# A hybrid trunk layer on eight cores: first blocks issued together, x by token groups, the mixer's loop turned

## The diff under test

It has four parts. The constants that were thirteen-odd small tensors become one, `cols`, and the larger ones are loaded behind x. The first four modulation blocks get slots of their own and are issued at once, with the first head's block behind them; x groups 1 and 2 wait for that block, and x is stored by token groups, in DRAM and on chip. The first norm is applied in two steps: VectorE multiplies x by the reciprocal norm in place, then scale and shift are applied by VectorE (5 of 8 feature blocks) and ScalarE (3). The list is turned: gates of head `nx` are projected ahead of and between the scores of head `hh`, whose outputs (`po`) and final states (`end`) move to the end of a turn; the scan's decay columns `ein`, `eout` and `mcol` get two copies.

```diff
-    order += [("ada", 0), ("rms", 0, 0), ("ada", 1), ("ada", 2), ("rms", 0, 1), ("ada", 3), ("mod", 0, 0), ("rms", 0, 2),
-              ("mod", 0, 1), ("pf", 0, 0), ("mod", 0, 2), ("pf", 0, 1), ("pf", 0, 2), ("gl", 0)]
-    order += [("pq", 0, tg) for tg in range(3)]
+    order += [("rms", 0, 0), ("xn", 0), ("ada", 0), ("ada", 1), ("ada", 2), ("ada", 3), ("mod", 0, 0), ("pf", 0, 0), ("pq", 0, 0)]
+    order += [("rms", 0, 1), ("xn", 1), ("mod", 0, 1), ("pf", 0, 1), ("pq", 0, 1)]
+    order += [("rms", 0, 2), ("xn", 2), ("mod", 0, 2), ("pf", 0, 2), ("gl", 0), ("pq", 0, 2)]
     order += [("gs", 0, 0), ("gs", 0, 1), ("v", 0), ("v", 1), ("v", 2), ("ge", 0, 0), ("v", 3), ("v", 4), ("v", 5), ("ge", 0, 1),
-              ("v", 6), ("v", 7), ("v", 8), ("v", 9), ("zog", 0), ("zog", 1), ("tr", 0, 0, 0), ("tr", 0, 0, 1)]
-    order += [("sc", 0, tg, 0) for tg in range(3)]
-    order += [("zog", 2), ("tr", 0, 1, 0), ("tr", 0, 1, 1)]
-    order += [("sc", 0, tg, 1) for tg in range(3)]
-    order += [("zog", 3), ("ada", 4)]
+              ("v", 6), ("v", 7), ("v", 8), ("v", 9), ("zog", 0), ("zog", 1), ("zog", 2), ("zog", 3)]
...
     for hh in range(3):
         nx = hh + 1
...
-        order += [("u", hh, 0, 0), ("u", hh, 0, 1), ("st", hh, 0)] + on[1] + [("pf", nx, 0)]
-        if hh == 2:
-            order.append(("ada", 5))
-        order += [("u", hh, 1, 0), ("u", hh, 1, 1), ("st", hh, 1)] + on[2] + [("pf", nx, 1)]
-        order += [("u", hh, 2, 0), ("u", hh, 2, 1), ("st", hh, 2), ("pf", nx, 2)]
-        order += [("gl", nx), ("end", hh)] + [("pq", nx, tg) for tg in range(3)]
-        order += [("gs", nx, 0), ("gs", nx, 1), ("po", hh, 0), ("po", hh, 1), ("ge", nx, 0), ("po", hh, 2), ("nm", hh, 0)]
-        order += zp[3 * hh:3 * hh + 2] + [("ge", nx, 1), zp[3 * hh + 2], ("nm", hh, 1)]
-        if hh == 2:
-            order.append(("ada", 6))
-        order += [("tr", nx, 0, 0), ("tr", nx, 0, 1)] + [("sc", nx, tg, 0) for tg in range(3)]
-        order += [("tr", nx, 1, 0), ("tr", nx, 1, 1)] + [("sc", nx, tg, 1) for tg in range(3)]
-        order += [("on", hh, 0), ("nm", hh, 2)]
+        order += [("pf", nx, 0), ("tr", hh, 0, 0), ("tr", hh, 0, 1)] + [("sc", hh, tg, 0) for tg in range(3)]
+        order += [("tr", hh, 1, 0), ("tr", hh, 1, 1)] + ada[hh] + [("pf", nx, 1)] + [("sc", hh, tg, 1) for tg in range(3)]
+        order += [("u", hh, 0, 0), ("u", hh, 0, 1), ("st", hh, 0), ("pf", nx, 2), ("gl", nx)] + nm[0] + [("pq", nx, 0)]
+        order += [("u", hh, 1, 0), ("u", hh, 1, 1), ("st", hh, 1), ("gs", nx, 0)] + nm[1] + nm[2]
+        order += [("pq", nx, 1), ("pq", nx, 2), ("u", hh, 2, 0), ("u", hh, 2, 1), ("st", hh, 2)] + on[0]
+        order += [("gs", nx, 1), ("ge", nx, 0)] + on[1] + zp[3 * hh:3 * hh + 3] + on[2] + [("ge", nx, 1)]
+        order += [("po", hh, 0), ("po", hh, 1), ("po", hh, 2), ("end", hh)]
...
+    order += [zp[9], ("ada", 6), ("tr", 3, 0, 0), ("tr", 3, 0, 1)] + [("sc", 3, tg, 0) for tg in range(3)]
+    order += [("nm", 2, 0), ("nm", 2, 1), ("tr", 3, 1, 0), ("tr", 3, 1, 1), ("nm", 2, 2), ("mg", 0, 0)]
+    order += [("sc", 3, tg, 1) for tg in range(3)]
+    order += [("u", 3, 0, 0), ("u", 3, 0, 1), ("st", 3, 0), ("on", 2, 0)] + p1[0] + [("u", 3, 1, 0), ("u", 3, 1, 1),
+              ("st", 3, 1), ("on", 2, 1), ("mg", 0, 1), ("u", 3, 2, 0), ("u", 3, 2, 1), ("st", 3, 2), ("on", 2, 2)]
+    order += p2[0] + p1[1] + [("mg", 0, 2)] + p2[1] + [("ada", 7), ("ada", 8), ("end", 3)]
+    order += [("po", 3, 0), ("po", 3, 1), ("nm", 3, 0), ("po", 3, 2), ("nm", 3, 1), ("on", 3, 0)] + p1[2]
...
         for b in range(4):
-            add_block(("ada", b), w_ada_d[b], b % 2)
+            add_block(("ada", b), w_ada_d[b], 10 + b)
...
+                elif kind == "xn":
+                    tg = it[1]
+                    t0, n, g = TGS[tg]
+                    dve.wait_ge(d_x[tg], 32)
+                    dve.wait_ge(a_rs, 2 * (tg + 1))
+                    for hf in range(2):
+                        xh = xT[tg][:, 4 * hf:4 * hf + 4, :]
+                        dve.tensor_tensor(xh, xh, rstd[:, t0:t0 + n].unsqueeze(1).broadcast_to([128, 4, n]),
+                                          ALU.mult).then_inc(v_xn, 1)
+                elif kind == "mod" and it[1] == 0:
...
+                    for kc in range(DVE_KC):
+                        dve.tensor_scalar(hT[:, kc, t0:t0 + n], xT[tg][:, kc, :], G1[:, kc, g:g + 1],
+                                          modT[:, kc, g:g + 1], ALU.mult, ALU.add).then_inc(v_h, 1)
...
-            load_block(0)
-            load_block(1)
+            for b in range(4):
+                load_block(wb_of[("ada", b)])
+            load_block(wb_of[("h", 0)])
+            pool.wait_ge(d_x[1], 32)
+            load_block(wb_of["v"])
+            pool.dma_start(out=pwb[:], in_=poolw_d.rearrange("g c d -> c g d")).then_inc(d_pw, 16)
...
+            sp.dma_start(out=cols[:], in_=cols_d).then_inc(d_cols, 16)
             x_load(0)
-            for tns, src in small:
-                sp.dma_start(out=tns[:], in_=src).then_inc(d_small, 16)
-            sp.dma_start(out=pw32[:], in_=poolw_d.rearrange("g c d -> c g d")).then_inc(d_small, 16)
+            sp.wait_ge(d_w[wslot[wb_of[("h", 0)]]], 16)
             x_load(1)
             x_load(2)
+            for tns, src in late_consts:
+                sp.dma_start(out=tns[:], in_=src).then_inc(d_late, 16)
```

More of the change, by code:

```diff
@@ L121, in plan @@
     p2 = [[("p2", g, tg) for tg in range(3)] for g in range(4)]
+    ada = [[("ada", 4)], [], [("ada", 5)]]
     for hh in range(3):
@@ L140, in plan @@
-    order += [("mg", 0, 1)] + p2[1] + [("ada", 7), ("mg", 0, 2), ("ada", 8), ("end", 3), ("po", 3, 0), ("po", 3, 1), ("nm", 3, 0),
-                                      ("po", 3, 2), ("nm", 3, 1), ("on", 3, 0)] + p1[2]
+        nm = [[("nm", hh - 1, tg)] if hh >= 1 else [] for tg in range(3)]
+        order += [("pf", nx, 0), ("tr", hh, 0, 0), ("tr", hh, 0, 1)] + [("sc", hh, tg, 0) for tg in range(3)]
+        order += [("tr", hh, 1, 0), ("tr", hh, 1, 1)] + ada[hh] + [("pf", nx, 1)] + [("sc", hh, tg, 1) for tg in range(3)]
@@ L213, in din @@
         return nc.dram_tensor(name, list(shape), dt, kind="ExternalInput").ap()
-    x_d = din("x", [128, KC, T])
-    cT_d = din("cT", [128, 16])
+    x_d = din("x", [128, KC * T])
+    cols_d = din("cols", [128, 132])
     s0_d = din("s0", [128, 4, 2, 128])
-    fneg_d = din("fneg", [128, 2, NT])
     poolM_d = din("poolM", [128, POOL_COLS], BF16)
@@ L261, in alloc @@
             return at(name, shape, dt, where)
-        xT = alloc("xT", [128, KC, T], F32)
+        xT = [alloc("xT%d" % tg, [128, KC, n], F32) for tg, (_, n, _) in enumerate(TGS)]
         sct = at("sct", [128, 2, T], BF16, 0)
@@ L277, in build_nc @@
         kn = alloc("kn", [128, T + HALF], BF16)
-        cT = alloc("cT", [128, 16], F32)
+        cols = alloc("cols", [128, 132], F32)
+        cT, badaT, g1c, g2c, fgc, lb0, lb1 = [cols[:, a:b] for a, b in (
+            (0, 16), (16, 64), (64, 72), (72, 80), (80, 88), (88, 96), (96, 104))]
+        hng, psc = cols[:, 104:108], cols[:, 108:112]
+        fneg = cols[:, 112:132].rearrange("p (d c) -> p d c", d=2)
         scT = alloc("scT", [128, 2, 8], BF16)
-        badaT = alloc("badaT", [128, 48], F32)
         modT = alloc("modT", [128, 48, 2], F32)
-        g1c = alloc("g1c", [128, 8], F32)
-        g2c = alloc("g2c", [128, 8], F32)
-        fgc = alloc("fgc", [128, 8], F32)
         G1 = alloc("G1", [128, 8, 2], F32)
         G2 = alloc("G2", [128, 8, 2], F32)
-        lb0 = alloc("lb0", [128, 8], F32)
-        lb1 = alloc("lb1", [128, 8], F32)
         lbc = alloc("lbc", [128, 8], F32)
         omlb = alloc("omlb", [128, 8], F32)
-        hng = alloc("hng", [128, 4], F32)
-        psc = alloc("psc", [128, 4], F32)
-        fneg = alloc("fneg", [128, 2, NT], F32)
         h0c = alloc("h0c", [128, 2, NT], F32)
@@ L297, in build_nc @@
         lin = alloc("lin", [128, 2, NT], F32)
-        ein = alloc("ein", [128, 2, NT], F32)
-        eout = alloc("eout", [128, 2, NT], F32)
-        mcol = alloc("mcol", [128, 2, NT], F32)
+        ein = alloc("ein", [128, 2, 2, NT], F32)
+        eout = alloc("eout", [128, 2, 2, NT], F32)
+        mcol = alloc("mcol", [128, 2, 2, NT], F32)
         pwb = alloc("pwb", [128, 4, 128], BF16)
@@ L314, in build_nc @@
         ktok = alloc("ktok", [128, 2, T], BF16)
+        o_xb = off[0]
         Xb = alloc("Xb", [128, 2, NT, 128], F32)
-        pw32 = at("pw32", [128, 4, 128], F32, off[0])
         q32 = alloc("q32", [128, T], F32)
+        o_zp = off[0]
         zpool = alloc("zpool", [128, NT, 512], BF16)
@@ L331, in build_nc @@
         assert o_fo[1] + FC * 256 <= R0 and o_fo[5] + FC * 256 <= o_bb
-        slots = (ring[:, 0], ring[:, 1], ring2, ring3) + tuple(fow)
+        first = [at("first%d" % q, [128, SLOT], BF16, o) for q, o in enumerate((o_zp, o_xb, R0 - 8 * T, o_bb))]
+        slots = (ring[:, 0], ring[:, 1], ring2, ring3) + tuple(fow) + tuple(first)
```

(97 more changed lines are left out.)

64 lines of the change are left out of this document (27 added, 37 removed).

## What the kernel has to compute

```python
h = rmsnorm(x, norm1_g) * (1.0 + scale1) + shift1      # scale, shift, gate: silu(c) @ w_ada + b_ada
zq, zf_fwd, zf_bwd, zi, zog, zpool, zga, zgb = jnp.split(h @ w_in, SPLITS, axis=-1)
o_a, S_f, S_b = hgrn2_branch(zq, zf_fwd, zf_bwd, zi, zog, lb, hgrn_norm_g, s0_fwd, s0_bwd)
pm = pool_minus_self_2d(zpool) if grid else pool_minus_self_1d(zpool)
o_b = jnp.einsum('btgc,gcd->btgd', pm.reshape(B, T, N_POOL_GROUPS, POOL_GROUP), pool_w)
o_b = o_b.reshape(B, T, D_B) * pool_scale
merged = jax.nn.sigmoid(zga) * (o_a @ w_branch_a) + jax.nn.sigmoid(zgb) * (o_b @ w_branch_b)
x = x + gate1 * (merged @ w_out)
h2 = rmsnorm(x, norm2_g) * (1.0 + scale2) + shift2
g_part, u_part = jnp.split(h2 @ w_ffn_in, 2, axis=-1)
x = x + gate2 * ((jax.nn.silu(g_part) * u_part) @ w_ffn_out)
# in the scan of a head, per step (forward; the backward one runs on flipped tokens):
# f = lb + (1 - lb) * sigmoid(zf);  S_t = diag(f_t) S_{t-1} + (1 - f_t) v_t^T;  o_t = S_t^T q_t
```

## Baseline

| what | before |
| --- | --- |
| median of 3 runs, us | 764.37 (763.46 to 806.48) |
| profiled execution: span of its slowest core, us | 758.5 (cores 745.7 to 758.5) |
| TensorE busy | 623.4 us, 82% |
| VectorE, ScalarE, GpSimd busy | 279.8, 252.7, 110.5 us |
| chain that ended last, by share | PE 69%, issue 7%, DMA 6%, DVE 6%, ACT 5%, SPq 3%, POOL 2% |
| moved by DMA | 72.13 MB, mean 95 GB/s |

### One profiled run, no edit

The page is one execution under the profiler, slowest core; times in us unless marked ns, Lnnn a source line. Parts: engine busy times, 40 slices in busy tenths (PEclk is TensorE's granted clock), DMA queues, the critical chain, the costliest instruction groups (busy, mean ns, idle before and its releaser), DMA issues.

```text
span 758.5 us, 11843 instructions; the slowest of 8 cores (745.7 to 758.5 us)
## 1 busy us (share of the span) xinstructions
PE 623.4 (82%) x3858; PEld 342.1 (45%) x3920; DVE 279.8 (37%) x487; ACT 252.7 (33%) x416; POOL 110.5 (15%) x185
## 2 busy tenths in 40 slices
PE   0043897968687677889999869999999999999995
PEld 0021344544344443545555334555555555444464
DVE  0004472385857622534334453222121221111333
ACT  0155853474738225112222556211111111112111
POOL 0000120665637313000000000000000000000000
PEclk9999999987869688989999988999999999999998
DMA  8895352550516857497537023454555322000203
GB/s 168 208 190 97 89 123 55 86 90 2 91 19 114 137 167 208 112 221 168 98 67 143 1 48 65 94 94 94 102 111 113 69 40 38 2 0 1 112 33 135
DMA packets 25514, 72.13 MB, mean 95 GB/s; under 512 B 3312, under 2 KB 12016, under 8 KB 21488
## 3 DMA queue, kind: packets, MB, share of 16 engines
q0 software_dynamic: 6912, 44.57, 34.3%
q1 hardware_dynamic: 18544, 26.81, 11.8%
HBM read 108.07 MB, written 7.86 MB: 153 GB/s over the span
## 4 chain that ended last, share of the span: by engine, by line
PE 69%; issue 7%; DMA 6%; DVE 6%; ACT 5%; SPq 3%; POOL 2%; DVEq 0%; ACTq 0%; POOLq 0%
PE ps L478 41%; PE ps L675 12%; PE ps L660 4%; PE ps L651 3%; SPq L1133 3%; DMA ring<-w_mrg 3%; PE ps L528 3%; ACT hT L726 2%; POOL Xb L1104 2%; DVE ntmp L892 2%; DMA ring<-w_ada 1%; PE ps L492 1%; DMA pw<-poolw 1%; PE ps L516 1%; DVE kT L925 1%
## 5 line engine op out<-in xcount | busy, mean ns | idle before, releaser
L478 PE MATMUL ps<-hT,ring 128*128 128x512 bf16 (+1 forms) x1784 | 346.8, 353 | 16.7 <-DMA ring<-w_mrg 7.6
L478 PEld LDWEIGHTS ps<-hT,ring 128*128 128x128 bf16 x1824 | 181.2, 100 | 175.6 <-issue 37.4
L1031 DVE TENSOR_TENSOR actT<-ps,silt 128x512 bf16<-128x512 f32 (+1 forms) x66 | 39.7, 602 | 146.8 <-PE ps L478 138.6
L844 ACT ACTIVATE silt<-ps 128x512 f32<-128x512 f32 (+1 forms) x66 | 34.6, 526 | 143.3 <-PE ps L478 142.8
L675 PE MATMUL ps<-actT,fow 128*128 128x512 bf16 (+1 forms) x390 | 71.7, 343 | 0.3
L1024 DVE SCALAR_TENSOR_TENSOR xT<-ps,modT,xT 128x512 f32<-128x512 f32 (+1 forms) x48 | 31.3, 660 | 94.7 <-PE ps L675 72.9
L710 ACT ACTIVATE sqb<-xT 128x512 bf16<-128x512 f32 (+1 forms) x48 | 25.9, 555 | 107.5 <-DVE xT L1024 74.2
L675 PEld LDWEIGHTS ps<-actT,fow 128*128 128x128 bf16 x396 | 38.8, 98 | 32.9
L492 PE MATMUL ps<-scT,ring 128*128 128x2 bf16 x384 | 11.9, 165 | 45.1 <-ACT scT L685 38.5
L660 PE MATMUL ps<-mergedT,ring 128*128 128x512 bf16 (+1 forms) x190 | 38.4, 364 | 0.2
L528 PE MATMUL ps<-ring,hT 128*128 128x512 bf16 x157 | 36.3, 389 | 0.9 <-ACT sqb L804 0.4
(11 more groups left out here) (120 smaller groups left out, 611.3 us busy)
## 6 DMA issues: line engine op xcount, KB each, us to landing
ring<-w_ada POOLq DMA_DIRECT2D x12, 1024.0 KB, 11.5
ring<-wffin POOLq DMA_DIRECT2D x11, 1024.0 KB, 8.3
xT<-x SPq DMA_DIRECT2D x8, 1024.0 KB, 18.7
ring<-w_mrg POOLq DMA_DIRECT2D x8, 768.0 KB, 8.8
fow<-wffout POOLq DMA_DIRECT2D x6, 704.0 KB, 11.1
y<-xT SPq DMA_DIRECT2D x8, 512.0 KB, 3.0
ring<-w_head POOLq DMA_DIRECT2D x4, 768.0 KB, 10.1
invb<-invc SPq DMA_DIRECT2D x4, 640.0 KB, 8.7
```

What stands on the lines that cost most here:

```text
L478: ins = pe.matmul(pt[:, 0:n], w[:, kc, :], hT[:, kc, t0:t0 + n], start=kc == 0, stop=kc == KC - 1)
L844: act.activation(silt[:, N[it] % 2, 0:n], ps_of(it, 0)[:, 0:n], AF.Silu, bias=0.0, scale=1.0).then_inc(a_ff, 1)
L1031: dve.tensor_tensor(actT[:, j, t0:t0 + n], ps_of(it, 1)[:, 0:n], silt[:, N[it] % 2, 0:n], ALU.mult).then_inc(v_act, 1)
```

## On the chip

The edit cost 2.3% of the run time.

| what | before | changed |
| --- | --- | --- |
| median, us | 764.51 (763.46 to 806.48, 4 runs) | 781.78 (779.33 to 882.25, 4 runs) |
| ratio to before | 1 | 1.0226, 95% interval 1.0195 to 1.0256 |
| span of the slowest core, us | 758.5 | 777.7 |

What follows compares the result with a forecast made beforehand. It took transfers first, then waits between engines, not TensorE's work, to set the time. 764.4 - 17 (start) - 13 (loop idle) - 4 (first head, clock) + 2 (merge's weights) = 732 us, range 715 to 751.

Steps and rivals of the forecast that it cites:

- The first projection near 50 us: Start: 6.8 MB ahead of the gates' first projection take 40 us at 169 GB/s, plus 2 to start and some 6 for modulation.
- The 6 us added for the modulation: Start: some 6 us for modulation, added to the transfer time ahead of the first projection.
- The value projection at 76 us, 17 us gained: Start: late x groups add about 18 us of transfer, each about 12 us of norm and modulation; begins at 76, not 93.3.
- Half of the loop's 27 us of idle time filled, 13 us gained, and 4 more: Head loop: projections fill half of TensorE's 27 us idle over three heads, 13 us; 4 us for first head and steadier clock.
- A steadier clock: Head loop: steadier TensorE clock, counted together with the first head as 4 us gained.
- The 2 us given back after the loop: After the head loop: the merge still waits for weights, 2 us lost.
- The strongest rival on record with the forecast: Block queue delays x, start gains 3 us; VectorE delays gates behind states, loop gains nothing: 761 us; within 2%, chance 0.13.

## Review

### Why the prediction was wrong

It forecast 732 us, 715 to 751; 781.78 us were measured. Its path through the start was right as far as the first projection, and the two gains behind that, 17 us at the start and 13 us and 4 more in the loop, both came out with the wrong sign. In the traces the time up to the value projection grew by 1.9 us, from there to the first matmul of the branches by 13.2, and behind it by 4.1.

**The main cause of the slowdown is the turned loop.** With the loop's list put back and all the rest of the change kept, the kernel took 766.77 us, 0.6% above before, against 2.3% for the whole change. The stage from the value projection to the branches took 218.7 us before, 231.9 in the changed kernel and 221.3 with the old list put back. Between the last two, which have all their matmuls' records, TensorE idled 50.9 and 44.9 us of the stage and was busy 181.0 and 176.4 us for the same matmuls: 6.1 us of the list's 10.6 are longer waits and 4.5 are slower matmuls. The 272 projections of 512 columns alone took 76.1 us in place of 71.6.

**The first projection near 50 us: right in its path, 6 us too late.** It summed 6.8 MB ahead of it at the rate of the first 20 us. It came at 43.7 us in place of 72.4, and the constants and the second pair of blocks are gone from the chain. The 6 us added for the modulation, which no row of before bore out, did not come on top: the fourth modulation block was in at 39.2 us, and the first group was modulated while the head's block, in at 43.2, still came.

**The value projection at 76 us, 17 us gained: failed.** The step took each late x group's norm and modulation as about 12 us, without a row for it, and let the two groups overlap. The second group took 18.1 us, from its landing at 53.8 us to its first projection at 71.9, the third 10.5, and they ran one after the other: the value projection started at 95.2 us, 1.9 us later than before. The third group's squares stood in ScalarE's list behind the second group's evictions and began at 80.5 us. With that norm listed ahead and nothing else altered, they began at 64.0 us, the value projection at 82.4, still 6 us behind the 76 forecast, and the kernel took 771.36 us.

**Half of the loop's 27 us of idle time filled, 13 us gained, and 4 more: failed, with the wrong sign.** The projections did go between the scores, but the same list put other work behind the gates. Three places showed.

- Outputs waited for a bank held until the head before is normalised, 9.4 us in two turns, as VectorE had prefix sums and gate products listed first. Listed ahead, this wait went, and 12.3 us came back at the keys' copies (7.1 us more) and the state buffer (5.2 us more): 781.89 us.
- Chunk states waited 5.9 us for a score bank, held by a norm behind the next gates' logarithms on ScalarE. This was no new wait but a moved one: before, the transposes had waited 10.0 us for it. With that norm ahead as well it fell to 1.1 us and the kernel took 777.46 us.
- The scaling and store of final states came last in a turn. The third head's store then met three weight blocks, took 18.6 us to land in the changed kernel and 24.7 in the one just told, and held up the last head's states. With the blocks held back the store landed within 6.7 us and the kernel took 773.5 us (ratio 1.0055 to 1.0215), as the pooling counts now waited in its place.

With these three and the third group's earlier norm the kernel took 760.92 us, 0.3% faster than before, so together they make up the loss. The three in the loop alone do not show that they are all of its share: they left 773.5 us, against 766.77 us with the old list, and the intervals of these two overlap. How much is each one's is not settled either, since a wait taken away brought up the next.

**A steadier clock: failed.** In the second turn the granted clock had been 0.50 for one stretch of about 12 us under transposes and scores; in the changed kernel it was low in three stretches, each behind a wait of TensorE, and these reached into projections. Those of 512 columns took 506 ns each in place of 407 and 16.6 us in place of 11.5. The turn's mean clock hardly moved, 0.83 and 0.80. That this costs some 5 us of the turn's 11 is read from the two traces; over the whole stage the slower matmuls are 4.5 us against the old list, at a mean clock of 0.87 and 0.86. The Trainium skill, "TensorE: Matmul & The Clock Gate", section "HAM oscillation — how this bites in real kernels", describes bursts of matmuls that start at the low clock because of the wait before them, there for a transfer; the trace agrees for waits on other engines, with 0.50, 0.50 and 0.62 granted behind the three. The start lost clock too, which the forecast did not count: 0.82 on the mean up to the value projection in place of 0.98, as the three groups' projections now stood apart by waits of 10.1 and 6.8 us. The second group's 24 matmuls took 7.94 us where the first group's had taken 6.72, so this cost 1.2 us there.

**The 2 us given back after the loop: undersized.** Branches and end took 4.1 us more (95.5 to 97.6 and 351.0 to 353.0 us), of which the traces explain only part by a longer wait for the merge's weights (7.3 us in place of 4.6). With the old list put back they took 448.9 us in all, 2.4 more than before, so some of it is not the list's.

The strongest rival on record with the forecast had VectorE's list delaying gates behind states, with no gain at all from the loop, 3 us from the start and 761 us. It left out that a wait moved onto a bank or a store can make the loop longer than it was.

### What to carry to other kernels

When every engine walks one list, moving an item moves it on all of them: for each item ask on each in-order engine what now stands behind it, which bank or buffer it keeps until then, and which store it lets out beside which load. Idle time in a stretch of small work isn't a sum to be halved; if the clock falls there anyway, keep the waits together under the scores: here three waits apart pushed projections under the low clock, some 5 us in one turn. An early first token group is worth little unless the later groups' norms stand ahead of its evictions.

### What the runs showed of the hardware that was not expected

The third head's store of final states landed within 6.7 us when three weight blocks of 1 MB were held back until it was in, and in 24.7 us beside them. TensorE's mean granted clock in one turn of the loop was nearly the same in two kernels (0.83 and 0.80) while their wide projections differed by a quarter in mean time (407 and 506 ns), because the low stretches lay under other work. The mean clock of the whole span misled the other way: it fell from 0.949 to 0.924 (median of a die's cores) in the kernel with the new start and the old list, which took only 0.6% longer, as most of the fall lay in a start that mostly waits.
